# Ten expert tiles loaded ahead of the experts, and gathered rows left unnormed

### What does this kernel compute?

```python
x = x + einsum('bse,ed->bsd', mix, w_out)          # pooling and dilated attention
x = x + moe(rmsnorm_2(x, g_ffn), ...)               # top 4 of 32 experts
gate = sigmoid(rmsnorm_2(x, g_ple) @ w_ple_gate)
x = x + (p @ w_ple_proj) * gate
return rmsnorm_2(x, g_final)

def moe(h, ...):                                    # for each token's chosen experts e
    g, u = split(h @ w_gate_up[e] + b_gate_up[e])
    g = minimum(g, 7.0); u = clip(u, -7.0, 7.0)
    y = ((u + 1.0) * g * sigmoid(1.702 * g)) @ w_down[e] + b_down[e]
    # out += gate * y
```

### Which lines change?

Ten tiles are loaded ahead of the experts in place of eight. Two places used once are added: slot 8 in `layer_mem`, which lies over constants of the first block that nobody reads any more, and slot 9 over `hT`. Tiles 0 to 4 are issued in the mix as its weights are read, tile 5 after the pool mixing, tile 6 after the last maximum of the attention; 7 and 8 follow `x_mixed`, and 9 the router's logits. From tile 10 on a tile waits for the one 10, then 9, then (from tile 18) 8 places before it. The order of the slots changes with it.

The rows are no longer normed ahead of the gather (`h2`): it takes rows of `x`, P1 holds rstd in place of 1, and the gain is multiplied in by VectorE as it copies the turned rows out of PSUM (ScalarE copied them before). The sum of squares of the first token tile is taken ahead of the copies of `hT`. The ten copies and additions that made the prefix count of ties are now two scans. The embedding is transposed in the mix, and half of its product (two of four units) is made behind the logits and kept in SBUF. In expert 0 the bias rows are added after two tiles.

```diff
+PRELOADED = (4, 3, 2, 1, 8, 6, 7, 0, 5, 9)
...
         ring = sb("ring", [P, RING * KC * NB])
         x = sb("x", [P, NT, D])
-        hT = sb("hT", [P, KC, S])
-        c_main = sb("c_main_sb", [P, C_N])
+        layer_mem = sb("layer_mem", [P, C_TRI + KC * NB])
+        c_main = layer_mem[:, 0:C_N]
+        taken = [C_N]
+
+        def layer_view(n):
+            taken[0] += n
+            assert taken[0] <= C_TRI + KC * NB
+            return layer_mem[:, taken[0] - n:taken[0]]
...
-        region = sb("region", [P, 19552 + KC * NB])
+        region = sb("region", [P, KC * S + 19552 + KC * NB])
+        hT = region[:, 0:KC * S].rearrange("p (k t) -> p k t", k=KC)
 
         def view(at, n):
-            return region[:, at:at + n]
+            return region[:, KC * S + at:KC * S + at + n]
...
-            return ring[:, slot * KC * NB:(slot + 1) * KC * NB] if slot < RING else view((19552, 11360, 15456)[slot - RING], KC * NB)
+            if slot < RING:
+                return ring[:, slot * KC * NB:(slot + 1) * KC * NB]
+            if slot < SLOTS:
+                return view((19552, 11360, 15456)[slot - RING], KC * NB)
+            return layer_mem[:, C_TRI:C_TRI + KC * NB] if slot == SLOTS else region[:, 0:KC * NB]
...
-        mixT = view(8192, 2048).rearrange("p (k t) -> p k t", k=KC)
-        pooledT = view(10240, 1024)
-        count = view(11264, 512)
-        wpool = view(11776, 512).rearrange("p (g c) -> p g c", g=4)
-        bout = view(12288, 1024)
-        bias2 = view(13312, 4096)
-        qkT2 = view(17920, 512)
-        aT2 = units(view(18432, 1024))
+        mixT = hT
+        bout = view(8192, 1024)
+        aT2 = units(view(9216, 1024))
+        qkT2 = view(10240, 512)
+        count = view(10752, 512)
+        pooledT = view(11360, 1024)
+        wpool = view(12384, 512).rearrange("p (g c) -> p g c", g=4)
+        bias2 = view(15456, 4096)
...
             for T in range(4):
-                sp.wait_ge(s(read[SEQ[T]][0]), read[SEQ[T]][1])
-                expert_tile(T, 0)
+                sp.wait_ge(s(read[PRELOADED[T]][0]), read[PRELOADED[T]][1])
+                expert_tile(T, 0, PRELOADED[T])
+            expert_tile(4, 0, PRELOADED[4])
             await_once(sp, "pooled")
             load(wr, a["w_router_2"][0].rearrange("(k p) e -> p k e", p=P), "ffn_in")
             load(brow, a["b_router_2"].broadcast_to([P, NE]), "ffn_in")
-            load(grow, a["g_ffn_2"].broadcast_to([P, D]), "g_ffn_in")
+            sp.dma_start(gX_rows.rearrange("p (j k) -> p j k", k=2), a["g_ffn_2"][0].rearrange("(j p k) -> p j k", p=P, k=2),
+                         allow_slow_non_contiguous=True).then_inc(s("ffn_in"), 16)
+            await_once(sp, "pmix_ps")
+            expert_tile(5, 0, PRELOADED[5])
+            sp.wait_ge(s("at_qkT_ps"), DEPTH * H + PAIRS)
+            load(ptok, a["p_2"][0, 0].rearrange("(t p) c -> p t c", p=P), "ple_in")
+            sp.wait_ge(s("at_max"), DEPTH * H + PAIRS)
+            expert_tile(6, 1, PRELOADED[6])
+            sp.wait_ge(s("at_y"), DEPTH * H + PAIRS)
+            load(wp_early, a["w_ple_proj_2"][0].rearrange(lay, p=P), "wp_in")
             sp.wait_ge(s("x_mixed"), 4)
-            load(ptok, a["p_2"][0, 0].rearrange("(t p) c -> p t c", p=P), "ple_in")
             load(biases[0:NE, :], a["b_down_2"][0], "bias_in")
             for g in range(2):
                 load(biases[NE * (g + 1):NE * (g + 2), :], a["b_gate_up_2"][0, :, g * D:(g + 1) * D], "bias_in")
             load(one_of, a["c_one_of"], "bias_in")
-            for T in range(4, 8):
-                expert_tile(T, T // 6)
-            for T in range(8, 6 * GROUP):
-                sp.wait_ge(s("tile_used"), T + 1)
-                expert_tile(T, T // 6)
+            for T in range(7, 9):
+                expert_tile(T, 1, PRELOADED[T])
+            await_once(sp, "logits_ps")
+            sp.wait_ge(s("rstd"), DEPTH + 2)
+            expert_tile(9, 1, PRELOADED[9])
+            for T in range(AHEAD, 6 * GROUP):
+                behind = 10 if T < 14 else 9 if T < 18 else 8
+                sp.wait_ge(s("tile_used"), len(SEQ) + T - behind + 1)
+                expert_tile(T, T // 6, SEQ[(T - 2) % 8])
             sp.wait_ge(s("rounds_known"), 1)
             rounds = sp.value_load(rounds_i[0:1, 0:1], min_val=1, max_val=ROUNDS)
             n_groups = sp.snap(rounds * (NE // GROUP))
@@ -537,13 +567,13 @@
                 e = sp.snap(r % (NE // GROUP))
                 for T in range(6 * GROUP):
                     sp.wait_ge(s("tile_used"), r * (6 * GROUP) + (T + 1))
-                    expert_tile(T, e * GROUP + T // 6)
+                    expert_tile(T, e * GROUP + T // 6, SEQ[(T - 2) % 8])
...
+            pe.wait_ge(s("ple_in"), 16)
+            for t in range(NT):
+                for k in range(2):
+                    mm = pe.transpose(pb[7][:, k * S + t * P:k * S + (t + 1) * P], ptok[:, t, k * P:(k + 1) * P], ident)
+            mm.then_inc(once("pT_ps"), 1)
...
-            pe.wait_ge(s("ffn_in"), 16 * 2)
+            pe.wait_ge(s("ffn_in"), 16 * 3)
             for t in range(NT):
                 mm = narrow(pb[0][:, t * NE:(t + 1) * NE], lambda k: hT[:, k, t * P:(t + 1) * P], lambda k: wr[:, k, :])
             mm.then_inc(once("logits_ps"), 1)
+            await_once(pe, "pT_sb")
+            pe.wait_ge(s("wp_in"), 16)
+            for g in range(2):
+                product(pb[5 + g][:, :], lambda k: pT[:, k, P:2 * P], lambda k: wp_early[:, k, g * NB:(g + 1) * NB], 2).then_inc(s("ple_ps"), 1)
...
-                        mm = pe.matmul(pb[3][hf * 64:(hf + 1) * 64, :], P1[:, t, :], h2[:, t, hf * NB:(hf + 1) * NB],
+                        mm = pe.matmul(pb[3][hf * 64:(hf + 1) * 64, :], P1[:, t, :], x[:, t, hf * NB:(hf + 1) * NB],
...
+                    if isinstance(r, int) and T < AHEAD:
+                        slot = PRELOADED[T]
+                        pe.wait_ge(s(f"w_in_slot{slot}"), 16 * (LOADED[slot] + 1))
+                    else:
+                        slot = SEQ[(T - 2) % 8]
+                        pe.wait_ge(s(f"w_in_slot{slot}"), 16 * (LOADED[slot] + 2 + (T - AHEAD) // 8 + r * (6 * GROUP // 8)))
...
-                for hf in range(2):
-                    for g in range(2):
-                        rows_of = slice(NE * (g + 1), NE * (g + 2))
-                        pe.matmul(pb[g][hf * 64:(hf + 1) * 64, :], chosen[rows_of, :], biases[rows_of, hf * NB:(hf + 1) * NB],
-                                  start=True, stop=False)
+
+                def bias_rows():
+                    for hf in range(2):
+                        for g in range(2):
+                            rows_of = slice(NE * (g + 1), NE * (g + 2))
+                            pe.matmul(pb[g][hf * 64:(hf + 1) * 64, :], chosen[rows_of, :], biases[rows_of, hf * NB:(hf + 1) * NB],
+                                      start=not first, stop=False)
+
+                if not first:
+                    bias_rows()
                 for j in range(4):
+                    if first and j == 2:
+                        bias_rows()
                     wj = weights(j).rearrange("p (k n) -> p k n", k=2)
                     for kk in range(2):
                         for g in range(2):
                             for hf in range(2):
                                 c = g * D + hf * NB
                                 mm = pe.matmul(pb[g][hf * 64:(hf + 1) * 64, :], XT[:, 2 * (j % 2) + kk, j // 2, :], wj[:, kk, c:c + NB],
-                                               start=False, stop=(j == 3 and kk == 1))
+                                               start=(first and j == 0 and kk == 0), stop=(j == 3 and kk == 1))
                     mm.then_inc(s("tile_used"), 1)
...
-            pe.wait_ge(s("h2_sb"), NT)
             gather()
             pe.wait_ge(s("X_sb"), 1)
             turn_gathered()
-            pe.wait_ge(s("ple_in"), 16)
-            for t in range(NT):
-                for k in range(2):
-                    mm = pe.transpose(pb[2][:, k * S + t * P:k * S + (t + 1) * P], ptok[:, t, k * P:(k + 1) * P], ident)
-            mm.then_inc(once("pT_ps"), 1)
...
             ple_rows(1)
-            ple_rows(2)
             pe.wait_ge(s("x_moe"), 4)
-            transpose16(blk(x), 8, None, 4, lambda: ple_rows(3))
+            transpose16(blk(x), 8, None, 4)
...
+            await_once(act, "pT_ps")
+            act.activation(pT, pb[7][:, :].rearrange("p (k t) -> p k t", k=2), ACT.Copy).then_inc(once("pT_sb"), 1)
             pair_oT(3)
 
+            def mixed_square(t):
+                act.wait_ge(s("x_mixed"), 2 * (t + 1))
+                me.do(act.activation(x_sq[:, t, :], x[:, t, :], ACT.Square, accum_out=ss[:, t:t + 1]))
+
+            mixed_square(0)
             copies16(7, lambda k: (hT[:, k, :], vec[:, V_FFN + k:V_FFN + k + 1]))
-            row_rstd(me, h2, "x_mixed")
+            mixed_square(1)
+            me.fence()
+            ss_rstd(me)
             await_once(act, "top_neg")
```

(104 more changed lines are left out.)

4 lines of the change are left out of this document (removed).

### What did one profiled run look like?

One profiled execution on the slowest core, in us unless ns is written; L12 is line 12 of the kernel. 1 busy time (PEld: TensorE's weight loads), 2 busy tenths in 40 slices (PEclk: granted clock), 3 DMA queues, 4 the chain that ended last, 5 costly groups with the idle time before them and its releaser, 6 DMA issues.

```text
span 2074.8 us, 25981 instructions
## 1 busy us (share of the span) xinstructions
PE 1989.0 (96%) x10322; PEld 1067.2 (51%) x10322; DVE 722.5 (35%) x2031; ACT 448.8 (22%) x1114; POOL 100.9 (5%) x84
## 2 busy tenths in 40 slices
PE   8999999999999999999997999999999999999998
PEld 7754667885864566885463333333333333333334
DVE  4668665212768566212143111111111111101112
ACT  2161555211052455211121000000000000000003
POOL 0031220000022121000000000000000000000000
PEclk9999999999999999999998999999999999999999
DMA  7633212343543311346719999999999999999992
GB/s 244 258 122 122 82 42 82 122 162 122 204 163 123 121 42 43 122 161 223 263 54 367 429 428 427 428 429 429 427 429 429 429 428 428 428 430 429 427 425 104
DMA packets 102998, 551.28 MB, mean 266 GB/s; under 512 B 8926, under 2 KB 13442, under 8 KB 77827
## 3 DMA queue, kind: packets, MB, share of 16 engines
q1 hardware_dynamic: 102914, 550.13, 65.9%
HBM read 546.90 MB, written 3.21 MB: 265 GB/s over the span
## 4 chain that ended last, share of the span: by engine, by line
PE 78%; DMA 17%; DVE 2%; ACT 1%; issue 1%; SPq 0%; DVEq 0%; ACTq 0%
PE bank L582 28%; PE bank L1147 13%; DMA ring<-w_gate_up_dram 8%; DMA region<-w_gate_up_dram 8%; PE bank L1173 8%; PE bank L705 6%; PE bank L945 3%; PE bank L930 3%; PE bank L1105 2%; PE bank L1091 2%; PE bank L1029 1%; PE bank L1139 1%; DMA ring<-w_in_dram 1%; PE bank L789 1%; PE bank L846 1%
## 5 line engine op out<-in xcount | busy, mean ns | idle before, releaser
L1147 PE MATMUL bank<-ring,region 128*64 128x512 f32 x1280 | 286.4, 596 | 16.2 <-DMA ring<-w_gate_up_dram 16.2
L582 PE MATMUL bank<-hT,ring 128*128 128x256 f32 x1280 | 284.6, 384 | 4.2 <-DMA ring<-w_in_dram 4.2
L2243 DVE TENSOR_SCALAR region<-bank 128x512 f32<-128x512 f32 x32 | 22.1, 692 | 717.9 <-PE bank L1147 717.9
L582 PEld LDWEIGHTS bank<-hT,ring 128*128 128x128 f32 x1280 | 244.7, 192 | 39.8 <-issue 4.8
L1147 PEld LDWEIGHTS bank<-ring,region 128*64 128x64 f32 x1280 | 87.5, 137 | 212.4 <-issue 174.2
L582 PE MATMUL bank<-ring,hT 128*128 128x512 f32 (+1 forms) x464 | 194.8, 577 | 0.0
L1147 PE MATMUL bank<-region 128*64 128x512 f32 x768 | 172.2, 595 | 13.5 <-DMA region<-w_gate_up_dram 13.5
L1173 PE MATMUL bank<-ring,region 128*64 128x512 f32 x640 | 142.6, 595 | 10.5 <-DVE region L2253 6.9
L582 PEld LDWEIGHTS bank<-ring,hT 128*128 128x128 f32 x464 | 87.5, 190 | 99.9 <-issue 98.5
L1583 ACT ACTIVATE region<-region 128x512 f32<-128x512 f32 x32 | 20.2, 630 | 519.9 <-DVE region L2243 519.9
L705 PE MATMUL bank<-ring,hT 128*128 128x512 f32 x256 | 129.2, 607 | 0.0
(11 more groups left out here) (356 smaller groups left out, 2178.4 us busy)
## 6 DMA issues: line engine op xcount, KB each, us to landing
ring<-w_gate_up_dram SPq DMA_DIRECT2D x80, 2048.0 KB, 31.0
region<-w_gate_up_dram SPq DMA_DIRECT2D x48, 2048.0 KB, 32.3
ring<-w_in_dram SPq DMA_DIRECT2D x44, 2048.0 KB, 7.9
ring<-w_down_dram SPq DMA_DIRECT2D x40, 2048.0 KB, 35.2
region<-w_down_dram SPq DMA_DIRECT2D x24, 2048.0 KB, 35.3
ring<-w_out_dram SPq DMA_DIRECT2D x5, 2048.0 KB, 8.0
ring<-rows_scratch SPq DMA_DIRECT2D x4, 2048.0 KB, 9.4
ring<-w_pa_dram SPq DMA_DIRECT2D x4, 2048.0 KB, 7.9
```

The lines of the kernel that those rows point to most:

```text
L582: mm = pe.matmul(dst, lhs(k), w(k), start=(k == 0), stop=(k == n_k - 1))
L1147: mm = pe.matmul(pb[g][hf * 64:(hf + 1) * 64, :], XT[:, 2 * (j % 2) + kk, j // 2, :], wj[:, kk, c:c + NB], start=False, stop=(j == 3 and k ...
L2243: dve.tensor_scalar(gm, pb[0][:, :], 7.0, None, ALU.min).then_inc(s("g_clamped"), 1)
```

### How fast was the old version?

| | |
|---|---|
| three runs | 2083.38, 2082.91, 2077.3 us, median 2082.91 us |
| profiled execution: its own time, its span | 2076.57 us, 2074.8 us |
| granted TensorE clock, mean | 0.995 |
| TensorE busy | 1989.0 us, 96% of the span |
| TensorE idle ahead of gate-up matmuls (L1147), ended by a w_gate_up load | 16.2 us (ring) and 13.5 us (region) |
| chain that ended last | PE 78%, DMA 17%, DVE 2% |

### What happened to the run time?

Change in run time: -0.49%.

| | before | after |
|---|---|---|
| median | 2080.6 us (2077.3 to 2083.38, 6 runs) | 2070.4 us (2067.6 to 2072.14, 6 runs) |
| ratio, 95% interval | | 0.9951 [0.9937, 0.9966] |
| profiled execution: own time, span | 2076.57, 2074.8 us | 2071.63, 2069.6 us |

The kernel became 10.2 us faster by the medians (0.49%). The two traces differ by only 5.2 us in their spans; the part on why the kernel became faster comes back to that.

What follows compares the result with a forecast made beforehand. Weight transfers bound the experts, the end being set by the stream's last wait for a slot. Early tiles 2, earlier expert 0 4.7 and tail 1 sum to nearly 8 us: 2075 us, range 2066 to 2082.

Steps and rivals of the forecast that it cites:

- the pace of the weights: In the experts: an expert's six weight tiles take 29.4 us to transfer, while TensorE needs 27.3 us.
- the term of 2 us: Before tile 18: extra early tiles turn into pauses of the transfers and give only 2 us by themselves.
- The start of expert 0: From the mix to expert 0: it starts earlier by 4.7 us, through norming, prefix steps and gather.
- The first two: Between mix and gather: norming leaves the path, about 3 us; two scans replace ten prefix steps, about 1.2 us.
- The third: At the gather: a better clock wins up to 2 us, embedding products take some back, 0.5 us net.
- The way to the other side: Mix waits for embedding or its weights, held-back products delay ranks at low clock: 2090 us; slower had chance 0.09.
- The tail: At the kernel's end: two embedding products leave, about 1 us.
- the worth of the early tiles: Three more tiles before the mix ends: 14.7 us if the stream never paused, 2 us because it will pause.
- The term for the start: Between mix and expert 0: an earlier start worth 4.7 us, from norming, prefix steps and gather.

Runs made afterwards that it cites:

- the four traces with the short way: Changed kernel unedited, traced twice (second run 2069.76 us); changed kernel with loads as before, 2074.24 us; changed kernel with tiles 4 to 6 held back, 2072.61 us.

### Why the kernel became faster, and the prediction held

**The main cause.** TensorE reached the experts sooner behind the mix, and so it freed sooner the slot that the stream of weight transfers waited for. The weights of an expert come as six tiles of 2 MB, numbered from expert 0, at 4.90 us a tile before and after. In the changed kernel the stream is last held up at tile 18, which waits until TensorE has used tile 10 in expert 1; where TensorE reaches that use earlier, the end moves by as much. From the last addition of the mix, the first gate-up product started after 13.4 us in place of 21.0. Up to the router's first step it was 3.2 us less, with no norming of 2.48 us ahead of it; from there to the mask of chosen experts 1.2 us less, with two scans for ten prefix steps; the ranks and the gather ran at full clock (the gather took 1.94 us for 3.68). The last 1.1 us are no gain: the bias rows moved behind two tiles, where they took 1.02 us.

With VectorE's steps between the mix and the gather made as long as before and the ten tiles kept, the kernel took 2077.16 us against 2069.76 on the same chip, 7.4 us more. Of that, 4.8 us are the later gather (14.1 us behind the mix for 9.3); the rest came with the low clock, which returned in the gather (3.71 us for 1.96) and in the first half of the gate-up product (8.42 for 7.09). With the loads put back to eight tiles and the short way kept it took 2074.24, 4.5 us more. The two aren't parts of one sum: each was taken from the changed kernel alone. The single steps of the short way were not run one by one. A second cause, a clock that is steadier than before, stands below.

**Bounded by the transfers.** The prediction said that the experts run at the pace of the weights, 29.4 us against TensorE's 27.3. That was right: from 1400 to 1500 us the transfers moved 429 GB/s at a share of 1.01, and in all traces where the last hold-up can be read it is 846 us from the start of tile 18 to the end of the last wait for weights.

The Trainium skill, "DMA: Bandwidth & Descriptors", section "Where 436 GB/s comes from", puts the ceiling of the fabric at 435 GB/s; 429 GB/s at a share of 1.01 agrees. The same section of the Trainium skill has the HBM side bind at about 358 GB/s for loads from HBM, which is 716 GB/s of a stack shared by two cores; the core that ran this kernel drew a steady 429 GB/s, and the measurement decides.

**The tiles ahead are worth little.** The prediction said that three tiles more before the mix ends give 2 us and not 14.7, as the ring is eight deep again from tile 18. That was right: the transfers moved only 62 GB/s from 1130 to 1140 us, where they had moved 320 before. With tiles 4 to 6 held back until the mix had ended, but ten slots, the kernel lost 2.9 us; with the loads wholly as before, 2.6 us by the trace and 4.5 by the medians. In the trace with the loads as before, tile 18 started 2.1 us behind that trace's own use of tile 10, which is the term of 2 us; what the medians show beyond it isn't explained. With the long way to the gather put back, the trace shows no gain from the ten tiles: the last wait ended 923.0 us after the mix, for 922.1 and 923.1 in two traces of before, as the low clock held TensorE up in expert 0. What loading early buys is bounded by how soon the stream could reach tile 18 without it: in the run with the tiles held back it had no pause, and was only 2.8 us later.

**The start of expert 0.** The prediction gave 4.7 us: about 3 for the norming, 1.2 for the prefix steps and 0.5 net for a better clock in the gather, less what the embedding's products ahead of the ranks cost. The first two measured 3.2 and 1.2 us. The third was too small: the matmuls of the ranks took 0.60 us for 1.47 and the gather 1.94 for 3.68, while the embedding's products ended 0.46 us behind the mask, so it came to about 2 us net. So expert 0 started 6.5 us earlier, and the first gate-up product 7.6, of which 1.09 are the bias rows, which the prediction left out and which returned as 1.02 us behind two tiles. By the use of tile 10, what counts, it was 3.6 us in the first trace and 5.2 in the second (73.8 us after the mix before, 70.2 and 68.6 after). The rest was given back to the clock: in each of the four traces with the short way TensorE's granted clock fell to 0.50 in expert 0, from a point between 1123 and 1126 us on, and biases and down product took up to 2.8 us longer than at full clock. The prediction reckoned with a clock that might be full in the gather, and not with one that falls later.

**The way to the other side.** The prediction feared that the mix would wait for the embedding, and that its products would hold back the ranks at the low clock, up to 2090 us. The embedding's transposes took 0.44 us of the chain in the mix, the products delayed the ranks by less than half a microsecond, and the clock was at 1.00 there.

**The tail.** The prediction said 1 us for two embedding products less. From the end of the last wait to the end of the span it took 63.5 us in each trace of before, and 62.4 and 62.5 after: about 1 us. No run changed the tail alone.

**Why the medians say more than the first two traces.** In these, the gain is 5.2 us of span: 5.8 by the last wait, 1.1 in the tail, less 1.8 by which the mix ended later. Of the 1.8, 0.44 are the embedding's transposes on TensorE; 1.3 is there already some 40 us ahead of the mix's end, and 0.4 in the second trace of the changed kernel. But the kernel before varies more. In its three traces TensorE waited 7.7 us or so for the router, and the clock was low behind it. In the first it was full again from about 1108 us on; the second was low once more for a few microseconds in expert 0 and 1.0 us later at the last wait; the third was low until about 1113 us and again from about 1130 to 1137, and was 5.4 us later at the last wait. The changed kernel has the embedding's products in that gap, and its clock was full through the gather in the four traces with the short way. That the products alone do this isn't shown: with the long way put back and the products kept, TensorE stood idle for 4.60 us behind them, and the gather ran at the low clock.

Twelve executions of the changed kernel spread over 4.5 us, and 23 of before over 7.7. Three traces of before have a mean span of 2076.6 us and two of after 2068.5, a gain of 8.1. The executions of before near 2083 us, which lift its median, were not caught in a trace. On the chip of the experiments the nine from 2082.48 us up have a mean granted clock of 0.989 or 0.990, as the third trace has (0.990), and the seven below 2079 us have 0.993 to 0.995. So they had more of the low clock; in which part of the kernel isn't shown.

The forecast of 2075 us in 2066 to 2082 and of a faster kernel held, with 2070.4 us measured and a gain of 10.2 for 8. The pace of the weights, the worth of the early tiles and the tail were right. The term for the start was too small at the first gate-up product, and it came out near the 3.6 and 5.2 us at the use of tile 10 partly by luck, since the low clock in expert 0, which the prediction left out, took the surplus back. The steadier clock of the changed kernel was missing from it too. How near 10.2 is to 8 also hangs on how many executions of before fell into its slower group.

### What carries over to other kernels?

Where a ring of buffers feeds a stage that is bound by transfers, find the last transfer that had to wait for a free buffer: the end stands at a fixed distance behind it (846 us here). What frees that buffer earlier, or a ring that stays deeper, counts, down to the time at which a stream without pauses would get there (in the run with the tiles held back the end came 2.8 us later with no pause at all). A stock laid in ahead, in slots that are used only once, turns into pauses of the stream as soon as the ring is back at its old depth. So price the latency ahead of the first consumer one for one, and the stock by what the stream could have caught up without it. And take several traces of each kernel where the medians and one pair of traces disagree.

### What did the runs show of the hardware?

The low clock doesn't need a long idle time ahead of it. Before, it was low (0.50) from about 1094 to 1107 us, and most of the 7.70 us in which TensorE waited for the router lie in this stretch:

```profile
1096.00:1099.00 3.00, 0.00 (x0) 0.00 (x0) 2.76 (x17) 1.74 (x3) 0.00 (x0) 0.50 0.99 415
```

In the changed kernel TensorE was busy for 15.00 of 15 us from 1105 to 1120, and the clock fell to 0.50 at about 1124 us in the middle of the down biases:

```profile
1105.00:1120.00 15.00, 15.00 (x74) 4.71 (x72) 1.43 (x5) 0.00 (x0) 0.00 (x0) 1.00 0.96 386
1120.00:1135.00 15.00, 14.37 (x48) 6.00 (x46) 5.10 (x12) 1.48 (x3) 0.00 (x0) 0.77 0.70 298
```

The Trainium skill, "TensorE: Matmul & The Clock Gate", section "What's actually happening", knows two states, 1.2 and 2.4 GHz, set by how busy the engine has been; the levels of 0.50 and 1.00 agree. What made the clock fall here, after 15 us of a busy engine and 0.63 us of idle time, the runs don't show.
